# Thirteen modulation tiles folded by VectorE, and a projection ahead of each state group's inputs

## The edit

Of the 27 modulation tiles between the gating rounds, 14 stay. Each of the other 13 streams in behind one of u's units (u0 to u6) or one pg product (pg0 to pg5). VectorE multiplies the tile by silu(c) in place, broadcast over 128 columns, and adds its eight chunks in three halvings; TensorE then sums over partitions with one matmul of 16 columns by ones. Their bias is added behind the merging rounds. ScalarE and VectorE look up to five tiles ahead, not three, in the stages with folded tiles and in v. At the state groups each projection is put ahead of its group's input product, and the output products follow one projection later in the order.

```diff
-MA, MB = 64, 64
-MODB_LATE = 27
-MODB = [MODB_LATE * n // (2 * NR) for n in range(2 * NR + 1)]
+MA, MB, MS = 64, 64, 16
+MODB_FOLD, MODB_LATE = 14, 27
+MODB = [MODB_FOLD * n // (2 * NR) for n in range(2 * NR + 1)]
+FOLDED = {f"u{n}": MODB_FOLD + n for n in range(7)} | {f"pg{n}": MODB_FOLD + 7 + n for n in range(6)}
...
     stage(f"u{_u}", ["BT"], True, lambda k, u=_u: ("u_gelu", u + 1))
+    if f"u{_u}" in FOLDED:
+        stage(f"modb{FOLDED[f'u{_u}']}", ["T"], False)
...
+        mods = psum[:, 6, :].rearrange("p (n r) -> p n r", r=MS)
...
+            def folded_modulation(name):
+
+                if name in FOLDED:
+                    k = FOLDED[name]
+                    pe.wait_ge(S("mod_folded"), k - MODB_FOLD + 1)
+                    mm(mods[:, k - MODB_FOLD, :], wchunk(TILE[f"modb{k}"], 0), ones[:, 0:MS], True, True)\
+                        .then_inc(PE, 1)
+
+            pe.wait_ge(S("v_read"), NB)
             for u in range(HG):
                 project(f"u{u}", h)
+                folded_modulation(f"u{u}")
...
                 project(f"pg{n}", ygs, ready="yg_ready" if n == 0 else None)
+                folded_modulation(f"pg{n}")
...
-            states_in(0)
             for c in range(NS):
-                if c:
-                    states_out(c - 1)
+                if c >= 2:
+                    states_out(c - 2)
                 if 1 <= c <= HEADS:
                     q_sum(c - 1)
                 project(BESIDE[c], h)
                 if c >= QROWS:
                     q_row(c - QROWS)
-                if c + 1 < NS:
-                    states_in(c + 1)
-            states_out(NS - 1)
+                states_in(c)
+            states_out(NS - 2)
...
                     project(name, h)
+                    if name == AFTER[0]:
+                        states_out(NS - 1)
...
-            def high_after(t):
-
-                while next_high[0] < len(WHOLE_OF) and WHOLE_OF[next_high[0]] <= t + RH:
+            def high_after(t, ahead=RH):
+
+                while next_high[0] < len(WHOLE_OF) and WHOLE_OF[next_high[0]] <= t + ahead:
+                    if ahead > RH and WHOLE_OF[next_high[0] - RH] > t:
+                        break
...
+            def fold_modulation(name):
+                if name in FOLDED:
+                    t = TILE[f"modb{FOLDED[name]}"]
+                    tile_here(ve, t)
+                    w = slot(t, 0, D).rearrange("p (c w) -> p c w", w=P)
+                    link(TT(w, w, silu_c.unsqueeze(2).to_broadcast([P, KD, P]), ALU.mult))
+                    for half in (4 * P, 2 * P):
+                        link(TT(slot(t, 0, half), slot(t, 0, half), slot(t, half, half), ALU.add))
+                    TT(wchunk(t, 0), wchunk(t, 0), wchunk(t, 1), ALU.add).then_inc(S("mod_folded"), 1)
...
             for n in range(8):
-                low_after(TILE[f"v{n}"])
+                if n == 7:
+                    fold_modulation("u0")
+                low_after(TILE[f"v{n}"], R)
             for n in range(NB + 1):
-                low_after(TILE[f"u{n}"])
+                fold_modulation(f"u{n + 1}")
+                low_after(TILE[f"u{n}"], R)
+                low_of_modulation(f"u{n}")
...
                 low_after(TILE[f"pr{n}"])
+                fold_modulation(f"pg{n}")
                 low_after(TILE[f"pr{n}"] + 1)
...
-                if c:
-                    low_after(TILE[BESIDE[c - 1]])
+                low_after(TILE[BESIDE[c]])
```

More of the change, by code:

```diff
@@ L105 @@
     stage(f"pg{_u}", ["BT"], True, lambda k, u=_u: ("pg_mul", u + 1))
+    if f"pg{_u}" in FOLDED:
+        stage(f"modb{FOLDED[f'pg{_u}']}", ["T"], False)
 for _u in range(KD):
@@ L500, in _, with fetch_modulation @@
             stream("v", "w_v", 8)
-            stream("u", "w_u", HG)
+            def fetch_modulation(name):
+                if name in FOLDED:
+                    k = FOLDED[name]
+                    fetch(TILE[f"modb{k}"], io["w_modb"][k])
+            for u in range(HG):
+                fetch(TILE[f"u{u}"], io["w_u"][u])
+                fetch_modulation(f"u{u}")
             fetch(TILE["mix"], io["w_sT"])
@@ L513, in _ @@
                 fetch(TILE[f"pg{n}"], io["w_pg"][n])
+                fetch_modulation(f"pg{n}")
                 if n == 1:
@@ L1161, in _, with high_of_modulation @@
                 high_after(TILE[f"rg{n}"])
+            def high_of_modulation(name):
+                if name in FOLDED:
+                    high_after(TILE[f"modb{FOLDED[name]}"], R)
             for half in range(2):
                 for kg in range(4):
-                    high_after(TILE[f"v{4 * half + kg}"])
+                    high_after(TILE[f"v{4 * half + kg}"], R)
                 tile_used(act, TILE[f"v{4 * half + 3}"])
@@ L1176, in _ @@
                 A(ug[:, n, :], bank(b), ACT.Gelu_apprx_tanh).then_inc(S("u_gelu"), 1)
-                high_after(TILE[f"u{n}"])
+                high_after(TILE[f"u{n}"], R)
+                high_of_modulation(f"u{n}")
                 if n < NB:
@@ L1201, in _ @@
                     A(mt[:, 2 * (n % 2) + j, :], bank(b), ACT.Tanh, scale=0.5).then_inc(S(f"{name}_tanh"), 1)
-                    high_after(TILE[f"{name}{n}"])
+                    high_after(TILE[f"{name}{n}"], (RH, R)[j])
                     input_map(2 * n + j)
-                    high_after(TILE[f"map{2 * n + j}"])
+                    high_after(TILE[f"map{2 * n + j}"], (RH, R)[j])
                     last = f"pr{n}" if j == 0 else f"pg{n}"
@@ L1209, in _ @@
                     else:
-                        high_after(TILE[last])
+                        high_after(TILE[last], R)
+                        high_of_modulation(last)
             def squares(k, src, first, ready):
@@ L1375, in _ @@
             high_after(TILE["f"])
-            act.wait_ge(S("f_abs"), 1)
+            act.wait_ge(S("f_dve"), 1)
             A(fl[1], fl[2], ACT.Exp, scale=-1.0).then_inc(S("f_act"), 1)
-            act.wait_ge(S("f_one"), 1)
+            act.wait_ge(S("f_dve"), 2)
             A(fl[4], fl[3], ACT.Ln).then_inc(S("f_act"), 1)
@@ L1489, in low, with low_after @@
                 TT(wl, slot(t, 0, size[t]), wh.bitcast(F32), ALU.subtract).then_inc(S("low_by_ve"), 1)
-            def low_after(t):
-                while next_low[0] < HALF[TILE["ui0"]] and WHOLE_OF[next_low[0]] <= t + RH:
+            def low_after(t, ahead=RH):
+                while next_low[0] < HALF[TILE["ui0"]] and WHOLE_OF[next_low[0]] <= t + ahead:
+                    if ahead > RH and WHOLE_OF[next_low[0] - RH] > t:
+                        break
                     if LOW[next_low[0]][0] == "low_by_ve":
@@ L1706, in _, with low_of_modulation @@
             ve.wait_ge(S("lru_done"), 2 * NR)
-            tile_used(ve, TILE[f"modb{MODB_LATE - 1}"])
+            tile_used(ve, TILE[f"modb{MODB_FOLD - 1}"])
             late = 16 + MODB_LATE
-            TT(mod[:, 16:late, 0:1], modb[:, 0:MODB_LATE, 0:1], bm[:, 16:late, 0:1], ALU.add).then_inc(S("mod_read"), 1)
+            TT(mod[:, 16:16 + MODB_FOLD, 0:1], modb[:, 0:MODB_FOLD, 0:1], bm[:, 16:16 + MODB_FOLD, 0:1], ALU.add)\
+                .then_inc(S("mod_read"), 1)
             ve.wait_ge(S("mod_read"), KD + 1)
             link(TS(hm2, mod[:, 16:24, 0], 0.5, None, ALU.mult))
-            link(STT(a2, mod[:, 32:40, 0], 1.0, V("g2"), ALU.add, ALU.mult))
+            ve.wait_ge(S("silu_ready"), 1)
+            def fold_modulation(name):
+                if name in FOLDED:
+                    t = TILE[f"modb{FOLDED[name]}"]
[5 more added lines that the diff above has]
+                    TT(wchunk(t, 0), wchunk(t, 0), wchunk(t, 1), ALU.add).then_inc(S("mod_folded"), 1)
+            def low_of_modulation(name):
+                if name in FOLDED:
+                    low_after(TILE[f"modb{FOLDED[name]}"], R)
             link(TT(gm, V("gfin"), V("mixg"), ALU.mult))
@@ L1793, in _ @@
                 merge_mul("pr", n, 0)
-                low_after(TILE[f"gg{n}"])
-                low_after(TILE[f"map{2 * n + 1}"])
+                low_after(TILE[f"gg{n}"], R)
+                low_after(TILE[f"map{2 * n + 1}"], R)
                 if n == KD - 1:
@@ L1798, in _ @@
                         split(link, mgs, k, mg[:, k, :]).then_inc(S("mg_split"), 1)
-                low_after(TILE[f"pg{n}"])
+                low_after(TILE[f"pg{n}"], R)
+                low_of_modulation(f"pg{n}")
                 merge_mul("pg", n, 1)
@@ L1814, in fold_square @@
                 TT(nrm[k][3], nrm[k][3], nrm[k][c % 2], ALU.add).then_inc(S("sq_used"), 1)
+            tile_used(ve, TILE[f"modb{MODB_LATE - 1}"])
+            link(TT(mod[:, 16 + MODB_FOLD:late, 0:1], mods[:, 0:MODB_LATE - MODB_FOLD, 0:1],
+                    bm[:, 16 + MODB_FOLD:late, 0:1], ALU.add))
+            link(STT(a2, mod[:, 32:40, 0], 1.0, V("g2"), ALU.add, ALU.mult))
             ve.wait_ge(S("xres_loaded"), 16)
@@ L2000, in _ @@
             ve.wait_ge(S("f_read"), 1)
```

(6 more changed lines are left out.)

## The computation

```python
# first block: 48 columns of 128 modulation values, six per feature
m_x = (jax.nn.silu(c) @ w_mod[l] + b_mod[l]).reshape(B, N_MOD, 1, D_MODEL)
hx = _modulate(x, g_norm1[l], m_x[:, 0], m_x[:, 1])
px = hx @ w_in[l]
# the gating rounds and the scans (both directions, x and ctx)
r = jax.nn.sigmoid(jnp.einsum('bthi,hij->bthj', xh, wa).reshape(B, T, W_R) + ba)
i = jax.nn.sigmoid(jnp.einsum('bthi,hij->bthj', xh, wx).reshape(B, T, W_R) + bx)
log_a = (-LRU_C * r * jax.nn.softplus(-lam)).astype(jnp.float32)
a = jnp.exp(log_a)
bt = jnp.sqrt(-jnp.expm1(2.0 * log_a)) * (i * xr)
hs, h_last = _linear_scan(a, bt, h0, reverse)
# what uses the modulation values of the tiles named "modb"
x = x + m_x[:, 2] * _mixer_out(px, yx_lru, *gmlp_and_merge)
h2 = _modulate(x, g_norm2[l], m_x[:, 3], m_x[:, 4])
x = x + m_x[:, 5] * _conv_ffn(h2, w_up[l], ...)
...
# second block: the state branch, 16 groups of states
xr = jnp.einsum('blgh,gph->blgp', ug, br)
xi = jnp.einsum('blgh,gph->blgp', ug, bi)
_, _, sr, si = lax.associative_scan(_complex_affine_combine, (lr, li, xr, xi), axis=1)
y = (jnp.einsum('blgp,ghp->blgh', sr, c_re) - jnp.einsum('blgp,ghp->blgh', si, c_im))
```

## Baseline

| | us |
|---|---|
| median of 3 runs | 3240.05 |
| lowest, highest | 3239.52, 3242.59 |
| the profiled execution, its time | 3241.85 |
| its span | 3240.0 |
| TensorE busy | 3171.5 (98%) |
| TensorE weight loads busy | 2513.9 (78%) |
| VectorE busy | 2060.2 (64%) |
| ScalarE busy | 1248.9 (39%) |
| chain that ended last, TensorE's share | 91% |

### One profiled run, no edit

The page is one execution under the profiler, slowest core; times in us unless marked ns, Lnnn a source line. Parts: engine busy times, 40 slices in busy tenths (PEclk is TensorE's granted clock), DMA queues, the critical chain, the costliest instruction groups (busy, mean ns, idle before and its releaser), DMA issues.

```text
span 3240.0 us, 37547 instructions
## 1 busy us (share of the span) xinstructions
PE 3171.5 (98%) x14084; PEld 2513.9 (78%) x14084; DVE 2060.2 (64%) x3455; ACT 1248.9 (39%) x2295; POOL 425.9 (13%) x186
## 2 busy tenths in 40 slices
PE   8999999999999999999999999999999999999999
PEld 7877778878778656767778888888888888888887
DVE  7678354367898899546646896777761455555554
ACT  4365222233223322235433335999982211111111
POOL 0000000014132000000002444333334000000000
PEclk9999999999999999999999999999999999999999
DMA  5243324332242454221122444676867555555553
GB/s 211 59 126 124 102 71 146 121 109 95 72 155 84 143 172 134 72 79 52 59 91 95 133 139 137 176 206 193 219 177 231 205 187 190 188 189 190 187 190 115
DMA packets 285845, 455.77 MB, mean 141 GB/s; under 512 B 148952, under 2 KB 156248, under 8 KB 285280
## 3 DMA queue, kind: packets, MB, share of 16 engines
q1 hardware_dynamic: 150560, 409.84, 37.9%
q10 hardware_dynamic: 135104, 43.52, 6.0%
HBM read 372.01 MB, written 81.26 MB: 140 GB/s over the span
## 4 chain that ended last, share of the span: by engine, by line
PE 91%; DVE 6%; ACT 1%; issue 1%; DMA 0%; POOL 0%; ACTq 0%; DVEq 0%
PE psum L644 91%; DVE wl L1489 1%; ACT wh L1077 1%; DVE yb L1701 0%; DVE psum L1865 0%; DVE trig L1584 0%; DVE lb L1692 0%; DVE st L1942 0%; DVE cs L1699 0%; DVE y L1703 0%; DVE trig L1587 0%; DVE trig L1586 0%; DVE trig L1589 0%; DVE trigw L1588 0%; DVE trigw L1585 0%
## 5 line engine op out<-in xcount | busy, mean ns | idle before, releaser
L644 PE MATMUL psum<-h_hi,wh 128*128 128x512 f32 x2144 | 857.0, 400 | 32.7 <-DVE h_lo L1633 13.2
L1489 DVE TENSOR_TENSOR wl<-ring,wh 128x1024 fp32r<-128x1024 f32 (+2 forms) x322 | 375.7, 1171 | 747.4 <-ACT wh L1077 746.4
L644 PE MATMUL psum<-h_lo,wh 128*128 128x512 f32 x2144 | 849.2, 396 | 0.0
L644 PE MATMUL psum<-h_hi,wl 128*128 128x512 f32 x2144 | 849.2, 396 | 0.0
L1077 ACT ACTIVATE wh<-ring 128x1024 fp32r<-128x1024 f32 (+2 forms) x492 | 504.6, 1027 | 813.5 <-PE psum L644 789.3
L2235 POOL TENSOR_TENSOR wl<-ring,wh 128x1024 fp32r<-128x1024 f32 x170 | 423.0, 2489 | 1784.3 <-ACT wh L1077 1784.3
L644 PEld LDWEIGHTS psum<-h_hi,wh 128*128 128x128 f32 x2144 | 406.4, 190 | 133.1 <-issue 40.6
L644 PEld LDWEIGHTS psum<-h_hi,wl 128*128 128x128 f32 x2144 | 405.8, 189 | 95.8
L644 PEld LDWEIGHTS psum<-h_lo,wh 128*128 128x128 f32 x2144 | 406.3, 190 | 88.5 <-issue 1.7
L644 PE MATMUL psum<-ews_hi,wh 128*128 128x512 f32 x1024 | 404.1, 395 | 0.7 <-ACT ga L1456 0.7
L644 PE MATMUL psum<-ews_hi,wl 128*128 128x512 f32 x1024 | 404.0, 395 | 0.0
(11 more groups left out here) (384 smaller groups left out, 3776.6 us busy)
## 6 DMA issues: line engine op xcount, KB each, us to landing
ring<-tables SPq DMA_DIRECT2D x256, 512.0 KB, 3.6
acts_scratch<-ga SPq DMA_DIRECT2D x128, 256.0 KB, 2.2
gates_scratch<-stage ACTq DMA_DIRECT2D x8, 4096.0 KB, 26.2
abuf<-acts_scratch SPq DMA_DIRECT2D x128, 256.0 KB, 3.8
gbuf<-gates_scratch SPq DMA_DIRECT2D x128, 256.0 KB, 4.0
ring<-w_up SPq DMA_DIRECT2D x44, 512.0 KB, 3.6
ring<-w_modb SPq DMA_DIRECT2D x32, 512.0 KB, 3.6
ring<-w_moda SPq DMA_DIRECT2D x16, 512.0 KB, 5.6
```

The source lines that it names most:

```text
L644: return nc.tensor.matmul(out, lhsT, rhs, start=first, stop=last, **kw)
L1489: TT(wl, slot(t, 0, size[t]), wh.bitcast(F32), ALU.subtract).then_inc(S("low_by_ve"), 1)
```

## Timing with the edit

The edit cost 0.58% of the run time.

| | us |
|---|---|
| before, median (lowest to highest, 4 runs) | 3241.32 (3239.52 to 3244.77) |
| after, median (lowest to highest, 4 runs) | 3259.79 (3257.68 to 3260.74) |
| ratio, 95% interval | 1.0058, 1.0043 to 1.0073 |
| the profiled execution of after, its time and span | 3260.74, 3258.9 |

What follows compares the result with a forecast made beforehand. TensorE was taken as busy for nearly the whole span, so only work or waits taken from it pay. Terms -11.5 + 2.5 + 3 + 1 - 5 = -10 us gave 3230 us, range 3222 to 3237.

Steps and rivals of the forecast that it cites:

- The step that failed: State groups: a projection first covers TensorE's 3.24 us wait for `turned`; 3.8 us of waits and 1.5 of clock, 5 us less.
- -11.5 for the gating rounds: Gating rounds with 14 tiles: 5 us gained in the first group, 2 to 3 in each later; last round ends 11.5 us sooner.
- +2.5 for the clock there: Gating rounds: new TensorE stops at two rounds bring the lower clock, 2.5 us back.
- +3 for the products: Folded tiles: 13 matmuls of 16 columns on TensorE, some 0.25 us each, cost 3 us.
- +1 of delay: Ahead of the first gating product, where VectorE is behind, the folding may cost 1 us.
- the 22.7 us of tiles: Gating rounds: thirteen tiles of 1.75 us leave TensorE, 22.7 us less work, not all of it gained.
- where I had 2.5: Folding: estimated at 2.5 us of VectorE a tile, fitting beside u's units.
- The way to a slower kernel that I named: Folds delay VectorE's low halves, TensorE waits 1 to 2 us at each of thirteen, gating gives 5 us: 3250 us; slower 0.06.

## Looking back

### Why the prediction was wrong

**The main cause.** The change put a projection ahead of each state group's input product, and with it, unseen, the small products that spread the roots of q's heads over all partitions ("rows of q", eight of them, one behind each projection from group 10 on; VectorE multiplies them into `qT` at the end of a group). TensorE then waited at them for VectorE's current group while VectorE's next inputs stood behind them in TensorE's order. That order made alone cost 22.7 us (3264.2 against 3241.4 us). The changed kernel with only the rows moved one projection later took 3234.8 us instead of 3259.8: 25 us, more than the whole loss.

**The step that failed** is the one on the state groups: "a projection first covers it: 3.8 us of waits and 1.5 of clock, 5 us less". I looked at the first group, where the wait was, and let the reordering act there alone. It acts on all sixteen groups. The wait for `turned` at the first group did go. But the stage of the state groups, from the first product of the normed input to the first one for `glu0`, grew from 214.8 to 237.8 us: 12.9 us of waits more (18.0 us for `qT` and for `ht`, which holds the squares and the root of q's heads, in place of 5.1 for `turned` and `st`, VectorE's turned states and its first step of a group), and 10.1 us more of TensorE's busy time for the same 720 matmuls, at a mean granted clock of 0.92 instead of 0.98. The diff shows the cause: `q_row` stands between `project` and `states_in`. Before, group c's inputs were issued ahead of projection c, and so ahead of the row behind it; now they follow both.

A row held back what stood behind it on TensorE. In the changed kernel the input product of group 10 needed nothing that came late, and yet started at 1250.59, behind a row that waited until 1248.62; with the row put behind it, it started at 1245.14, while that row waited until 1249.94. By the Trainium skill, "TensorE: Matmul & The Clock Gate", section "The mechanism", matmuls keep strict first-in-first-out order in start and end; the trace agrees.

**How the loss divides.** With each row behind its group's inputs and nothing else changed the kernel took 3252.9 us: the circle between the two engines in groups 10 to 15 costs about 7 us. What is left, about 18 us, is the wait for the root at group 10 (4.63 us in the changed kernel, 4.16 there), as the row still comes a projection and an output product sooner after its group's inputs than before; and the end, where row 7, the last, waits for all of group 15 (5.72 and 4.48 us) and the next projection, the output product and VectorE's reading of it stand behind it. How much of these 18 us is each one's was not run alone. The profiled executions of that kernel and of the one with the rows one projection later differ by 14.3 us in the stage (228.4 and 214.1 us; the medians differ by 18.0 in all): 4.1 us of it stand ahead of group 14's output product, which starts 195.1 and 191.0 us into the stage, and 10.2 behind it. So the end is the larger part.

**The projection ahead was worth little in itself.** With the whole change kept and only the rows one projection later, the stage took 214.1 us, 0.7 less than before, where I had put 5. At the first group the forecast came in part: the 3.8 us of waits became 1.7, now for ScalarE's square of q's first head, whose sum stands ahead of group 0's output product in the new order, and the granted clock from 1140 to 1160 us was 1.00 instead of 0.91. At group 10 the wait for `turned` grew from 1.3 to 2.0 us, with a lower clock there as before. And behind the wait for the stage's norm (6.5 us in each) 14 products came slowly instead of 9, 1 us more; why is not shown. Against the folds alone (3236.1 us) the kernel with folds, projection ahead and moved rows took 3234.8 us; their ranges overlap.

**The folds: right, and nearly in size.** My terms for them were -11.5 for the gating rounds, +2.5 for the clock there, +3 for the products and +1 of delay: -5. With the folds alone the kernel gained 5.3 us. That the 22.7 us of tiles would not all come back, as TensorE is held by the four banks while VectorE scans, showed as said: 11.9 us of waits for ScalarE in place of 2.2. The rounds' end was forecast 9 us sooner. The first projection behind them started 9.3 us sooner, the sixth 7.7, as VectorE's low halves held TensorE for 4.3 us there in place of 3.1. The 16-column product adds 0.23 us to a unit (5.81 us from one to the next in u's stage, of which 24 matmuls at 0.2325 us are 5.58): 3 us for thirteen. A fold took VectorE 2.6 us (instructions of 1.22, 0.69, 0.42 and 0.29 us), where I had 2.5. Of a wait for a fold the stage shows one, 0.57 us. How the four terms split the 5.3 us was not measured one by one.

**The way to a slower kernel that I named** was late low halves, and gating rounds held by VectorE that give only 5 us. Neither came: the waits for VectorE's low halves up to the second block's norm were 8.8 us instead of 8.6, and the rounds gave 9. I had looked for a way to lose time in the first part of the change only, and asked nothing of the kind of the second.

### What to carry to other kernels

When the order on an in-order engine changes, write out the new order with every small product in it, and ask of each what it waits for and who waits for what stands behind it; not only at the place where the wait to be hidden was. A product that waits for the end of another engine's turn must not stand ahead of that engine's next inputs. Where products share a ring of banks, a moved product also moves the point at which its bank is asked for.

### What the runs showed of the hardware

- The reciprocal of `ht`, 8 partitions x 512, took 3.33 us on VectorE; that of a norm, 128 partitions x 512, took 3.35 us. Fewer partitions did not shorten it here, and 3.3 us of the wait of 4.63 us for the root are this one instruction.
- Around a wait of 4.63 us the mean granted clock was 0.74 over 20 us, and the next output product took 6.08 us instead of 3.60. Over the stage of the state groups the waits grew by 12.9 us, and the same 720 matmuls took 10.1 us more of busy time (219.8 instead of 209.6), at a mean clock of 0.92 instead of 0.98: nearly as much was lost behind the waits as in them. The Trainium skill, "Advanced Engine Details and Errata", section "Clock Domains", says that the array's clock is gated to 1.2 GHz when idle; the trace agrees, as a row of q took 2.04 us behind the wait of 4.63 us and 2.07 behind one of 5.72, against 1.12 at the full clock.
